# Hybrid decoder step on one core: the merged trunk stage with its attention output product in float32r parts and a new order of steps

**Profile.** The page is one execution under the profiler, slowest core; times in us unless marked ns, Lnnn a source line. Parts: engine busy times, 40 slices in busy tenths (PEclk is TensorE's granted clock), DMA queues, the critical chain, the costliest instruction groups (busy, mean ns, idle before and its releaser), DMA issues. The chain is left out here.

```text
span 4553.0 us, 51704 instructions
## 1 busy us (share of the span) xinstructions
PE 3773.5 (83%) x19412; PEld 2815.3 (62%) x19412; DVE 2012.8 (44%) x3143; ACT 1542.8 (34%) x2547; POOL 561.2 (12%) x858
## 2 busy tenths in 40 slices
PE   8999965899994663668568888559999999999997
PEld 6778843655562551443355655348788788788775
DVE  3122135777764776322244544323443444444333
ACT  3122123344445454211133434122342342343232
POOL 2001001355554000212000000000000000000000
PEclk9999965999997776767588889679999999999999
DMA  4233222111111002634152231133333333333222
GB/s 148 87 96 122 75 55 72 42 45 31 43 32 63 6 29 72 233 120 142 40 150 67 81 96 49 59 111 97 107 123 113 107 111 125 107 111 102 75 74 77
DMA packets 285996, 397.66 MB, mean 87 GB/s; under 512 B 51332, under 2 KB 189875, under 8 KB 284291
## 3 DMA queue, kind: packets, MB, share of 16 engines
q1 hardware_dynamic: 246838, 288.35, 20.7%
q0 software_dynamic: 29664, 100.59, 6.5%
q10 hardware_dynamic: 9248, 5.46, 0.4%
HBM read 324.49 MB, written 71.92 MB: 87 GB/s over the span
## 5 line engine op out<-in xcount | busy, mean ns | idle before, releaser
L2705 DVE TENSOR_TENSOR ff_wl<-ff_w_raw,ff_w 128x2048 fp32r<-128x2048 f32 x128 | 293.4, 2292 | 309.9 <-ACT ff_w L2593 308.6
L2497 PE MATMUL ff_p<-ff_h,ff_wl 128*128 128x512 f32 x1024 | 402.3, 393 | 25.4 <-DVE ff_wl L2705 17.7
L2558 PE MATMUL ff_p<-ff_w,ff_yl 128*128 128x512 f32 x1024 | 403.6, 394 | 11.2 <-DVE ff_yl L2715 9.6
L2558 PE MATMUL ff_p<-ff_wl,ff_yh 128*128 128x512 f32 x1024 | 400.5, 391 | 0.0
L2497 PE MATMUL ff_p<-ff_h,ff_w 128*128 128x512 f32 x1024 | 400.4, 391 | 0.0
L2497 PE MATMUL ff_p<-ff_hl,ff_w 128*128 128x512 f32 x1024 | 400.3, 391 | 0.0
L2558 PE MATMUL ff_p<-ff_w,ff_yh 128*128 128x512 f32 x1024 | 400.2, 391 | 0.0
L1490 ACT ACTIVATE att_e<-att_p 128x512 f32<-128x512 f32 (+3 forms) x432 | 205.3, 509 | 310.3 <-PE att_p L1378 308.2
L2593 ACT ACTIVATE ff_w<-ff_w_raw 128x2048 fp32r<-128x2048 f32 x128 | 244.6, 1911 | 150.2 <-PE ff_p L2558 113.0
L1542 DVE TENSOR_REDUCE att_mx<-att_p 128x1 f32<-128x512 f32 (+3 forms) x432 | 230.1, 571 | 85.3 <-PE att_p L1409 60.5
L2715 DVE TENSOR_TENSOR ff_yl<-ff_y,ff_yh 128x512 fp32r<-128x512 f32 x256 | 171.3, 689 | 199.6 <-ACT ff_yh L2607 199.6
(11 more groups left out here) (747 smaller groups left out, 7603.9 us busy)
## 6 DMA issues: line engine op xcount, KB each, us to landing
ff_w_raw<-in_w_ff SPq DMA_DIRECT2D x128, 1024.0 KB, 5.4
att_raw<-scratch_feat SPq DMA_DIRECT2D x72, 256.0 KB, 4.1
scratch_feat<-proj_f SPq DMA_DIRECT2D x68, 256.0 KB, 2.0
smp_fox_kv<-in_cache_fox_kv SPq DMA_DIRECT2D x64, 256.0 KB, 5.4
smp_fox_kv<-in_cache_fox_kv POOLq DMA_DIRECT2D x64, 256.0 KB, 5.7
proj_w_raw<-in_w_in POOLq DMA_DIRECT2D x24, 512.0 KB, 4.0
trunk_raw<-scratch_group SPq DMA_DIRECT2D x16, 768.0 KB, 5.4
proj_w_raw<-in_w_in POOLq DMA_DIRECT2D x40, 256.0 KB, 4.1
```

Source lines behind the costliest of these rows:

```text
L2497: last = mm(p[:, bank, :], lhs(a, c), b[:, c, :], start=(c == 0 and a is wl), stop=(c == KC - 1 and a is w and b is h))
L2558: last = mm(bank, a[:, v % NY, cols], b[:, U % 2, o:o + 512], start=(q == 0 and s == 0 and a is yl), stop=(q == UB - 1 and s == 3 and a is ...
L2705: v_.tensor_tensor(wl[:, U % 2, :], w_raw[:, U % 2, :], w[:, U % 2, :].bitcast(F32), ALU.subtract).then_inc(w_lo, 1)
```

**Timings so far.**

| | us |
|---|---|
| median of 3 runs (lowest to highest) | 4558.48 (4545.18 to 4558.86) |
| the profiled execution | 4554.66 |
| its span, first to last instruction | 4553.0 |
| PE busy over the span | 3773.5 (83%) |
| DVE, ACT, POOL busy | 2012.8, 1542.8, 561.2 |
| mean granted TensorE clock over the span | 0.881 |

**Reference program.**

```python
groups = jnp.concatenate([_rms(o_a, gm[:256]), o_b, _rms(o_c, gm[512:768]), _rms(o_d, gm[768:])], axis=-1)
y = groups @ W['w_out'][l]                       # 1024 x 1024
x = x + _rms(y, W['norms'][l, 1])
h = _rms(x, W['norms'][l, 2])
q = h @ W['xa_wq'][l]                            # 1024 x 256, 4 heads of 64
s = jnp.einsum('bqhd,bmhd->bhqm', q, kv[:, :, 0]) * (64 ** -0.5)   # 256 memory tokens
o = jnp.einsum('bhqm,bmhd->bqhd', jax.nn.softmax(s, axis=-1), kv[:, :, 1]).reshape(B, L, -1) @ W['xa_wo'][l]   # 256 x 1024
x = x + _rms(o, W['norms'][l, 3])
h = _rms(x, W['norms'][l, 4])                    # input of the MLP
```

**Patch.** Only `stage_trunk` changes.

1. `product_out` works in float32r parts: `o` becomes `oh` + `ol` (ACT copies to float32r, DVE subtracts), `wo` becomes `oh_w` + `ol_w`, and 12 float32r matmuls of 512 columns take the place of 8 float32 ones. `wo` is no longer loaded by itself; its two halves go through the staging buffers as weight chunks 10 and 11.
2. The lists by step are replaced by one fixed sequence on each engine with new positions. `sum_squares`, `turn_first`, `turn_probs` use other PSUM regions, so that other waits apply.
3. `tmp` is gone: `post` writes its intermediate into `xn`, so it waits for the transposes that read the tile before. `h3` has one buffer in place of two, so `take_second` waits for the store of the tile before it. `load_groups` is issued one tile further ahead of `load_x`, and `combine` and `square` of the next even tile come at the end of the pair before.

```diff
-    XR, MT, NW = 4, MEM // P, 10
+    XR, MT, NW = 4, MEM // P, 12
...
-        wo = r.sb("wo", [P, 2, D])
+        oh_w, ol_w = r.sb("oh_w", [P, 2, D], F32R), r.sb("ol_w", [P, 2, D], F32R)
...
             sp.wait_ge(w_lo, NW)
+            load_groups(2)
             for n in range(2, N):
-                load_groups(n)
+                if n + 1 < N:
+                    load_groups(n + 1)
                 load_x(n)
...
             def product_out(n):
-                pe.wait_ge(o_out, n)
+                pe.wait_ge(o_lo, n)
+                if is_b(n) and n + 3 < N:
+                    pe.wait_ge(rs_read, n + 4)
...
-                        last = mm(p[:, region, cols], o[:, c, :], wo[:, c, cols], start=(c == 0), stop=(c == 1))
+                        for a, b in ((ol, oh_w), (oh, ol_w), (oh, oh_w)):
+                            last = mm(p[:, region, cols], a[:, c, :], b[:, c, cols], start=(c == 0 and a is ol),
+                                      stop=(c == 1 and a is oh and b is oh_w))
...
             def post(n, region, k, rstd, posted, count, done):
...
+                if count > 1:
+                    dve.wait_ge(turned1 if k == 0 else turned2, count - 1)
+                tmp = xn[0:rs_, k // 2, :]
...
-            def copy_out(n):
-                dve.wait_ge(o_mm, n)
+            def out_low(n):
+                dve.wait_ge(o_hi, n)
...
             def take_second(n):
                 dve.wait_ge(turned2, n)
-                if n > 2:
-                    dve.wait_ge(h_stored[n % 2], 16 * ((n - 1) // 2))
+                if n > 1:
+                    dve.wait_ge(h_stored, 16 * (n - 1))
```

More of the change, by code:

```diff
@@ L4452, in _, with parts @@
                 now, before = u < NPAIR, 1 <= u <= NPAIR
-                for s in range(16):
-                    if now:
+                def parts(first, end):
+                    for s in range(first, end) if now else ():
                         product(a if s < KC else b, s % KC)
[L4456 to L4477, removed]
-                    if s == 12 and u + 1 < NPAIR:
-                        sum_squares(a + 2)
-                    if s == 13 and before:
-                        values(b - 2)
-                    if s == 14 and before:
-                        product_out(b - 2)
-                    if s == 15 and before:
-                        turn_second(a - 2)
@@ new lines, in _ @@
+                parts(0, 4)
+                if now:
+                    sum_squares(b)
+                if u >= 2:
+                    turn_second(b - 4)
+                parts(4, 5)
+                if u <= NPAIR:
+                    turn_first(b - 2)
+                parts(5, 7)
+                if u <= NPAIR:
+                    query(u - 1)
+                parts(7, 8)
+                if before:
+                    score(a - 2)
+                parts(8, 9)
+                if before:
+                    score(b - 2)
@@ L4487, in _ @@
+                parts(13, 15)
+                if before:
+                    product_out(b - 2)
+                if before:
+                    turn_second(a - 2)
+                parts(15, 16)
         @block.scalar
@@ L4597, in _ @@
             y_high(1)
+            square(2)
             for u in range(NPAIR + 2):
@@ new lines, in _ @@
+                if before:
+                    exponent(a - 2)
+                if now:
+                    norm_x1(a)
+                if before:
+                    copy_probs(a - 2)
+                    exponent(b - 2)
+                    out_high(a - 2)
+                if u + 1 < NPAIR:
+                    square(a + 2)
+                if before:
+                    copy_probs(b - 2)
+                    norm_second(a - 2)
+                if now:
+                    h_high(a)
+                if before:
+                    out_high(b - 2)
@@ L4768, in _ @@
             dve.wait_ge(consts, 48)
+            combine(2)
             for u in range(NPAIR + 2):
@@ new lines, in _ @@
+                if u <= NPAIR:
+                    post_first(b - 2)
+                if u >= 2:
+                    normalise_second(b - 4)
+                if u <= NPAIR:
+                    normalise_first(b - 2)
+                if u >= 2:
+                    take_second(b - 4)
+                if now:
+                    scaled(b)
+                if u <= NPAIR:
+                    h_low(b - 2)
+                if now:
+                    y_low(b)
+                if before:
+                    maximum(a - 2)
@@ new lines, in _ @@
+                if now:
+                    post_first(a)
+                if before:
+                    weigh(a - 2)
+                    maximum(b - 2)
+                if now:
+                    normalise_first(a)
+                if u + 1 < NPAIR:
+                    combine(a + 2)
+                if before:
+                    weigh(b - 2)
+                    out_low(a - 2)
+                    post_second(a - 2)
+                if now:
+                    h_low(a)
+                if before:
+                    out_low(b - 2)
@@ L4822, in stage_sample_out @@
+                if u + 1 < NPAIR:
+                    scaled(a + 2)
+                if before:
+                    normalise_second(a - 2)
+                if u + 1 < NPAIR:
+                    y_low(a + 2)
+                    combine(b + 2)
+                if before:
+                    take_second(a - 2)
+                    post_second(b - 2)
 def stage_sample_out(nc, I, O, S, K):
```

239 lines of the change are left out of this document (93 added, 146 removed).

**Estimate beforehand.** Bound: queue order, with PE waiting for small DVE and ACT tasks. Pairs 2 to 6 98.9, pair 1 11.1, pair 7 12.7, drain 7, head -0.5: 129 us off 4554.66 gives 4425.5, stated as 4427, range 4406 to 4475.

**Effect.** New time over old: 0.971, so faster.

The changed kernel takes 4421.4 us (median of 4 runs, 4417.3 to 4429.6) against 4557.1 us of the kernel before beside it (4 runs, 4545.2 to 4558.9): ratio 0.971, 95% interval 0.9688 to 0.9732. That is 136 us less. The profiled execution took 4429.56 us, its span 4427.9, 125.1 less than the span before. The forecast was 4427 in a range of 4406 to 4475.

What follows compares the result with a forecast made beforehand.

Steps and rivals of the forecast that it cites:

- What bounds the kernel: Full trunk pair: queue order binds, 68.3 us being 12.6 idle, 7.3 lost at half clock, 48.3 PE work.
- The second product: product_out: 12 float32r matmuls (2.82 us) replace 8 float32 ones (3.44), 1.2 us less PE work a pair.
- The walk: Queues of PE, DVE and ACT followed through a full pair: 48.1 us, 1.4 of it waits, no gap over 1 us.
- The store of h3: take_second with one buffer: landing 7.8 us, 0.6 late, query waits 0.1 to 0.4; 48.5 us taken per full pair.
- The clock: PE's granted clock, lost behind idle gaps and the 32-column query before, stays at 1.00 in pairs 2 to 7.
- Rival 3: Transposes and small products between pieces 12 and 13: clock falls without idle, 1.8 us a pair, total 4439; chance 0.06.
- Head: Before pair 1: two weight chunks and earlier combine(2), square(2) cost some 5 us, mostly given back; net 0.5 later.
- Drain: After the last pair: last tile's transposes go earlier and both products are shorter, 7 us off 66.13, between 0 and 9.
- (1): The gap before product_out(B) lives on through a longer ACT chain: 6.9 us in each of 7 pairs, 4475; chance 0.12.
- (2): The h3 store lands at 9.5 us or later in each pair, 2 us a pair more, 4441; chance 0.08.
- (4): Clock never returns in steady pairs: PE work doubles, a pair takes about 95 us, total about 4760; chance 0.02.
- (5): The order does nothing as the same chains only move: 1.2 us less PE work a pair, 4549; chance 0.03.

Runs made afterwards that it cites:

- the order alone: Changed kernel's new order with the old float32 second product, ten weight chunks and o copied by DVE alone: 4429.3 us, ratio 0.9727 to the kernel before.
- The two steps put back: Changed kernel with norm_x1(a) back behind exponent(b-2): 4476.7 us; separately, with combine(b) and square(b) back in the pair they serve: 4435.6 us (one profiled run each).
- the norm put back: Changed kernel with norm_x1(a) back behind exponent(b-2) on ACT: 4476.7 us in one profiled run.
- the fourth version: Changed kernel with combine(2), square(2), sum_squares(b), turn_second(b-4) and wo rounding later, tile 2's groups loaded before the last-weight-chunk wait: 4423.4 us.

**Why the prediction was right, point by point.**

- **What bounds the kernel.** Right. 68.3 us were split into 12.6 of waits, 7.3 of half clock and 48.3 of PE's work. With the order alone, which leaves PE's work as it was, PE is busy 48.32 us in a pair of 48.71 at clock 1.00: the split's remainder, measured. (The clock is given to two digits, which leaves 0.2 us either way in the remainder; that it agrees more closely is chance.)
- **The second product.** 1.2 us a pair less for PE: 1.05 by the busy times. Right as work, but its worth was taken as if it came on top of the order. In the sum it made 8 us of seven pairs; together with its chunks in the head it brought 1.7 by the stages.
- **The walk.** 48.1 us a pair, measured 48.11. The wait at turn_second(b-4), 0.8, is 0.45, the one at turn_probs(B), 0.6, is 0.39. That the length is right to 0.01 is partly luck: the walk had 1.4 us of waits and so 46.7 of work, where the trace has 0.84 and 47.27. `out_low(B)` was to end 42.9 us after the start of piece 0 with 0.1 of slack; it ended at 42.85 (2524.91 - 2482.06) with 0.2. Pair 1, taken as 47.7 without a walk of its own, is 48.71: PE waits 0.65 us at sum_squares(4) and 0.86 at turn_first(2) there, for DVE. The two steps put back bear out the walk's reasons for those two chains: each brought back a wait at the place where its chain ends.
- **The store of h3.** Landing 7.8 us, measured 7.1; take_second late by 0.6, measured not late, with 0.15 to spare. Hence 48.11 and not 48.5, 2 us in five pairs. The risk itself is real: the same store made DVE wait 0.3 to 0.9 us in one or two pairs of five other profiles, one of them of the changed kernel itself (0.45).
- **The clock.** 1.00 in pairs 1 to 7, as expected. Rival 3 had the clock falling in the run of transposes and small products; the window 2515.19 to 2522.20, which holds turn_probs, product_out, turn_first, values and sum_squares between two pieces, is at 1.00. The rule of the Trainium skill ("TensorE: Matmul & The Clock Gate", Part 4: PE-mode transpose) that transposes don't count as PE being busy speaks of a transpose mode. The kernel makes these with `nc.tensor.transpose`, and the trace records them as products with `ident` and doesn't say in which mode. No fall came behind them here; with 512-column products among them, no run shows what a longer run of transposes alone would do.
- **Head.** Mis-sized: +0.5 predicted, +3.6 measured. The same stretches of the kernel before were:

```profile
2289.71:2334.13 44.42, 18.48 (x73) 9.95 (x73) 21.10 (x34) 17.36 (x29) 0.00 (x0) 0.69 0.81 242
2334.13:2379.55 45.42, 40.31 (x184) 33.35 (x184) 17.49 (x30) 14.33 (x33) 1.31 (x2) 0.82 0.39 101
```

  Tile 1's first piece is 2.1 us later (46.56 against 44.42), close to the 2.4 of the chunks. But pair 0, which was to give back nearly that, is 1.4 us longer (46.84 against 45.42). The small waits went, as said: the 2.62 us before sum_squares(3) is 1.10. In their place combine(2) waited 5.19 us for its gates, and sum_squares(2) 3.21 behind it, at half clock. Of the 1.4 us, 1.0 is PE's busy time (41.30 against 40.31), and 0.4 is idle. So the step that was off is "most of this is given back behind it": the waits given back were there, and a new one with half clock behind it took their place:

  ```profile
  2349.73 2.74 PE L4362 MATMUL trunk_p<-trunk_sq,ones 128*128 128x128 f32 x12 [3.21 <-DVE trunk_xn L4718]
  ```
- **Drain.** -7 predicted, -5.5 measured. PE's busy time in it fell from 34.23 to 31.37 us at the same granted clock of 0.74; the 7 was a lump, so no single term of it can be named as wrong.
- **The rivals.** (1) A gap before product_out(B): none in pairs 1 to 6, though its slack was 0.2 us; in pair 7 one of 1.03 us, with the clock at 1.00. What it would have cost, 6.9 us a pair, is borne out by the norm put back, which cost 6.6 at another place. (2) not in this execution, but by 0.15 us. (4) and (5) fell with the pairs.

The sum of the errors: head 3.1, pair 1 1.0 and drain 1.5 less than forecast, pairs 2 to 7 2.4 more: 129 became 126, and the profiled execution took 4429.6 for the 4425.5 worked out for it. So errors of 5.6 us one way and 2.4 the other partly cancelled. The median, 4421.4, lies 5.6 us under the forecast of 4427, within the spread between executions (4417.3 to 4429.6).

**What to carry to other kernels.**

Take the time of a steady loop apart into waits, time at half clock, and the rest: the rest is what a better order can reach, and here one did to within 0.8 us. Then walk each engine's queue by the recorded durations; the walk had its pair right to 0.1 us (and waits and work to 0.6 each), and the estimate was off where transfers compete and where the pipeline fills. An edit's worth depends on what else binds: by the stages, the same product was worth 20 us in the old order and 2 in the new one.

**What the runs showed of the hardware.**

- One length of wait, two prices. Behind a wait of 2.36 us PE's granted clock fell in five pairs, which became 3.2 to 3.5 us longer, and not in a sixth, which became 1.8 longer. Behind waits of 4.43 us the stretch at 1.2 GHz was 3.2 or 6.6 us in the same kernel.
- One 512 KB store landed in 3.9, 7.8, 7.1 (above) and 7.9 us (in the pair of 48.48 us). What else was moving differed. A buffer that is reused within such a time has its slack in the landing, not in the issue.
- Four loads of 96 KB kept SP's queue 2.7 to 2.9 us where the DMA share over that time was 0.71 (in the full pairs and late in the head), and 3.4, 3.9, 4.8 and, in the fourth version, 6.0 us where it was 0.90 or more. The two go together in these traces; no run shows which makes the other.

Left open: why half clock ended inside the float32r product and not inside the float32 one of the earlier trace rows behind about the same gap; what a second buffer for h3 would give; and how much of the 124.4 us comes from the other PSUM regions and the earlier loads, which no run put back by themselves.
